# Sum of squares before a norm: two parts on TensorE in place of three, one chunk more on GpSimd

### What is the reference?

```python
def rms_norm(x, g):
    x32 = x.astype(jnp.float32)
    y = x32 * lax.rsqrt(jnp.mean(x32 * x32, axis=-1, keepdims=True) + RMS_EPS)
    return y.astype(x.dtype) * g

for l in range(DEPTH):                                        # DEPTH = 2
    h = rms_norm(x, norm1_g[l]) * (1.0 + sc1) + sh1
    x = x + g1 * token_mixer(h, ...)                          # its last step is "@ w_out"
    h = rms_norm(x, norm2_g[l]) * (1.0 + sc2) + sh2
    x = x + g2 * conv_ffn(h, w_up, conv_w, conv_b, w_down)    # its last step is "@ w_down"
return rms_norm(x, final_g)
```

### What does the change do?

GpSimd squares chunk 6 as well and adds it to its sum, so that its signal comes after chunk 6 in place of chunk 5. ScalarE's square of chunk 6 is gone, and so is the second of the three parts on TensorE (four matmuls of 128 tokens). The first part now stands ahead of the last step of chunk 7's matmuls, where it stood three steps from the end. In GpSimd's queue the square of chunk 6 stands ahead of the next low part of weights (`low(l, 19)` behind `w_out`, `low(l + 1, 0)` behind `w_down` of the first layer).

```diff
@@ -593,7 +593,7 @@
                     g.tensor_tensor(sq[:], xT[:, c8, :], xT[:, c8, :], ALU.mult)
                     pool.drain()
                     g.tensor_tensor(hm[:, 2, :], hm[:, 2, :], sq[:], ALU.add)
-                if c8 == KD - 3:
+                if c8 == KD - 2:
                     pool.drain().then_inc(s_sqa, 1)
                 else:
                     pool.drain()
@@ -687,7 +687,7 @@
                 last.then_inc(s_mixa, 1)
                 for q in range(4):
                     for c8 in (2 * q, 2 * q + 1):
-                        if c8 < KD - 2:
+                        if c8 < KD - 1:
                             square(KD + 2 * KD * l, 2 * l + 1, c8)
                     if q < 3:
                         low(l, 16 + q)
@@ -748,7 +748,6 @@
                 if late is not None:
                     act.wait_ge(s_ag, late)
                 act.wait_ge(s_ss, norm - 1)
-                s.activation(hm[:, 0, :], xT[:, KD - 2, :], ACT.Square).then_inc(s_sql, 1)
                 for a in range(2):
                     part = slice(a * T // 2, (a + 1) * T // 2)
                     if a == 0:
@@ -1677,13 +1676,11 @@
                     for t in range(TT):
                         if i == 0 and t == 0:
                             pe.wait_ge(s_sqa, n)
-                        elif i == 1 and t == 0:
-                            pe.wait_ge(s_sql, 3 * n - 2)
-                        elif i == 2 and t % 2 == 0:
-                            pe.wait_ge(s_sql, 3 * n - 1 + t // 2)
-                        last = m(bank[7][:, t:t + 1], hm[:, (2, 0, 1)[i], t * P:(t + 1) * P], ones[:, 0:1],
-                                 start=i == 0 and t == 0, stop=i == 2, skip_group_check=True)
-                if 2 in parts:
+                        elif i == 1 and t % 2 == 0:
+                            pe.wait_ge(s_sql, 2 * n - 1 + t // 2)
+                        last = m(bank[7][:, t:t + 1], hm[:, (2, 1)[i], t * P:(t + 1) * P], ones[:, 0:1],
+                                 start=i == 0 and t == 0, stop=i == 1, skip_group_check=True)
+                if 1 in parts:
                     last.then_inc(s_ss, 1)
 
             def spread(n):
@@ -1786,10 +1783,8 @@
 
                 for e in range(2):
                     for kk in range(nk):
-                        if e == 1 and kk == nk - 3:
+                        if e == 1 and kk == nk - 1:
                             sum_squares(n, (0,))
-                        if e == 1 and kk == nk - 1:
-                            sum_squares(n, (1,))
                         at = kk * 256 + e * P
                         hi, lo = rhs(kk)
                         ins = three(banks[e], w_hi[:, u % HI, at:at + P], w_lo[:, slot_of(l, u), at:at + P], hi, lo,
@@ -1797,12 +1792,12 @@
                     ins.then_inc(s_used if e else s_half, 1)
                 if n == 2 * L:
                     tokens(0)
-                    sum_squares(n, (2,))
+                    sum_squares(n, (1,))
                     tokens(1)
                 else:
                     pe.wait_ge(s_xu, KD * n + 6)
                     keep_clock(4, spare)
-                    sum_squares(n, (2,))
+                    sum_squares(n, (1,))
                     keep_clock(3, spare)
                     spread(n)
                     keep_clock(6, spare)
```

### Where does the old version spend its time?

How to read it: one execution, slowest core, us unless ns; L and a number is a source line. 1 busy time by engine, 2 the same in 40 slices (tenths; PEclk the granted TensorE clock), 3 DMA queues, 4 the chain that set the end, 5 groups by cost and what they waited for, 6 DMA issues and landing times.

```text
span 1437.8 us, 17612 instructions
## 1 busy us (share of the span) xinstructions
PE 1407.8 (98%) x7086; PEld 1161.9 (81%) x7086; DVE 633.4 (44%) x1068; ACT 518.8 (36%) x690; POOL 660.0 (46%) x306
## 2 busy tenths in 40 slices
PE   6999999999999999999999999999999999999998
PEld 5888878887788888888878888787878888888886
DVE  5856267575644455443141555675442212211131
ACT  5412364561433333321132235455434333333112
POOL 3533225327454555455533522525345545554562
PEclk8999999999999999999999999999999999999999
DMA  9832120124466666664432312100223333323231
GB/s 364 281 102 85 59 81 8 58 91 146 117 188 190 195 189 178 190 202 139 139 112 68 117 60 75 44 1 1 59 60 111 93 88 110 96 88 106 81 107 59
DMA packets 181990, 163.20 MB, mean 114 GB/s; under 512 B 16053, under 2 KB 147605, under 8 KB 181909
## 3 DMA queue, kind: packets, MB, share of 16 engines
q1 hardware_dynamic: 180720, 161.83, 35.9%
q10 hardware_dynamic: 1189, 0.25, 0.1%
HBM read 159.96 MB, written 2.10 MB: 113 GB/s over the span
## 4 chain that ended last, share of the span: by engine, by line
PE 76%; issue 10%; POOL 5%; POOLq 3%; DVE 2%; ACT 1%; DMA 1%; ACTq 0%; DVEq 0%; SPq 0%
PE psum L1704 19%; PE psum L1706 19%; PE psum L1705 19%; PE psum L1739 4%; PE psum L1740 4%; PE psum L1742 3%; POOL w_lo L578 2%; POOLq L659 1%; PE psum L1748 1%; PE psum L1896 1%; POOLq L660 1%; ACT w_hi L769 1%; POOL sqb L663 1%; PE psum L1684 1%; POOL mixt L657 1%
## 5 line engine op out<-in xcount | busy, mean ns | idle before, releaser
L578 POOL TENSOR_TENSOR w_lo<-w_raw,w_hi 128x2048 fp32r<-128x2048 f32 x75 | 346.5, 4621 | 420.5 <-ACT w_hi L769 419.1
L769 ACT ACTIVATE w_hi<-w_raw 128x2048 fp32r<-128x2048 f32 (+2 forms) x103 | 191.0, 1854 | 567.5 <-PE psum L1706 466.8
L1704 PE MATMUL psum<-h_hi,w_hi 128*128 128x512 f32 x928 | 367.3, 396 | 1.4 <-POOL w_lo L578 1.4
L1706 PE MATMUL psum<-h_hi,w_lo 128*128 128x512 f32 x928 | 361.6, 390 | 0.0
L1705 PE MATMUL psum<-h_lo,w_hi 128*128 128x512 f32 x928 | 361.2, 389 | 0.0
L1704 PEld LDWEIGHTS psum<-h_hi,w_hi 128*128 128x128 f32 x928 | 174.5, 188 | 36.5 <-POOL w_lo L578 2.2
L1706 PEld LDWEIGHTS psum<-h_hi,w_lo 128*128 128x128 f32 x928 | 174.2, 188 | 36.7
L1705 PEld LDWEIGHTS psum<-h_lo,w_hi 128*128 128x128 f32 x928 | 174.4, 188 | 34.2
L583 POOL TENSOR_TENSOR w_lo<-w_raw,w_hi 128x1792 fp32r<-128x1792 f32 (+2 forms) x28 | 112.4, 4013 | 134.5 <-ACT w_hi L769 134.5
L1597 DVE SCALAR_TENSOR_TENSOR fy<-psum,par,fy 128x511 f32<-128x511 f32 x44 | 33.0, 750 | 269.3 <-ACT fy L995 269.3
L1704 PE MATMUL psum<-hid_hi,w_hi 128*128 128x512 f32 x352 | 137.8, 392 | 0.0
(11 more groups left out here) (290 smaller groups left out, 1914.8 us busy)
## 6 DMA issues: line engine op xcount, KB each, us to landing
w_raw<-in_ffn_up SPq DMA_DIRECT2D x88, 512.0 KB, 5.0
a_raw<-in_ada_w SPq DMA_DIRECT2D x56, 512.0 KB, 4.7
w_raw<-in_w_in SPq DMA_DIRECT2D x48, 512.0 KB, 4.5
w_raw<-in_ffn_down SPq DMA_DIRECT2D x32, 512.0 KB, 4.3
w_raw<-in_w_out SPq DMA_DIRECT2D x16, 512.0 KB, 4.3
a_raw<-in_ada_w SPq DMA_DIRECT2D x7, 1024.0 KB, 6.3
w_raw<-in_ffn_down SPq DMA_DIRECT2D x16, 384.0 KB, 3.1
a_mqk<-in_ada_w SPq DMA_DIRECT2D x4, 1024.0 KB, 8.7
```

What stands on the lines that cost most here:

```text
L578: g.tensor_tensor(w_lo[:, slot_of(l, u), :], w_raw[:, slot_of(l, u), :], w_hi[:, u % HI, :].bitcast(F32), ALU.subtract).then_inc(s_lo, 1)
L769: s.activation(w_hi[:, u % HI, 0:n], w_raw[:, r, 0:n], ACT.Copy).then_inc(s_hi, 1)
L1704: m(ps, l_hi, r_hi, start=first, stop=False)
L1706: return m(ps, l_lo, r_hi, start=False, stop=last)
```

### What were the times without the change?

| | |
|---|---|
| median of three runs | 1439.31 us (1438.98 to 1440.26) |
| span of the profiled execution | 1437.8 us |
| TensorE matmul busy | 1407.8 us (98%) |
| GpSimd busy | 660.0 us (46%) |
| VectorE busy | 633.4 us (44%) |
| ScalarE busy | 518.8 us (36%) |
| mean granted TensorE clock | 0.996 of full speed |

### Faster or slower?

The kernel needs nearly the same time, 0.38% more.

The change makes the kernel slower: 1445.18 us, the median of five runs (1444.68 to 1446.66), against 1439.31 us; the ratio is 1.0038, 95% interval 1.0027 to 1.0049. The profiled execution spans 1443.0 us, where 1437.8 stood before.

The account below looks back on a forecast made before the run. TensorE was taken to set the pace where the change acts, so work leaving its queue brings the rest forward at four norms: 1439.3 - 3.6 = 1435.7 us, range 1434.8 to 1437.2.

Parts of the forecast that it names:

- One part of the sum costs 0.91 us, four norms bring 3.6 us: At each of four norms TensorE loses one part of the sum, 2.29 - 1.38 = 0.91 us; four give 3.6 us.
- Moving the first part later costs nothing by itself: On TensorE, the first part standing two steps later was forecast to cost nothing: the same matmuls run in another order.
- The signal comes 2.6 us after chunk 6, and the w_out units have more room than the w_down units: In the last w_down unit GpSimd signals at about 1423.5, TensorE asks at 1423.8: no wait; w_out has one step more room.
- The strongest way to the other side is that TensorE waits 1.1 us at each norm: GpSimd starts late or works slower, so TensorE waits 1.1 us per norm against 0.91 saved: 1440.1 us; chance of slower 0.03.

### Why was the prediction wrong?

**The cause.** The kernel became slower because, at the two norms behind w_out, GpSimd could not begin the square that it was newly given. Its queue holds there, ahead of that square, the 4.6 us subtraction that makes the low part of the first up-projection unit. In the first layer GpSimd entered it 0.6 us before chunk 6 was ready, and squared the chunk 3.9 us late (at 357.47 us, where it was in xT at 353.53). TensorE, which now asks for GpSimd's sum one step before the end of its unit, sat idle for 2.5 us there and for 2.8 us in the second layer, and soon after each wait its clock fell to half. With the subtraction put behind the square, and nothing else altered, the kernel took 1435.8 us in place of 1445.2: 3.45 us less than before the change (1439.25 us beside it). That is the shown cause. The Trainium skill, "TensorE: Matmul & The Clock Gate", "Architectural detail: the array is 16× 32×32, not 1× 128×128", calls GpSimd's queue strictly first in, first out on each of its cores; the trace agrees, since the square waited behind the subtraction for 3.9 us with its input ready.

**"One part of the sum costs 0.91 us, four norms bring 3.6 us": right in mechanism and nearly in size.** With the subtraction put behind the square each of the four norms gains 0.83 to 0.92 us in the trace, and the run as a whole 3.45 us. With the w_out norms returned to their old form the two w_down norms alone brought 1.65 us.

**"Moving the first part later costs nothing by itself": right only where its signal is early.** The part was moved to a place where TensorE asks for it with the last three matmuls of the unit still to come, so whatever GpSimd is late by stops the whole rest: 2.5 and 2.8 us at the two norms behind w_out.

**"The signal comes 2.6 us after chunk 6, and the w_out units have more room than the w_down units": this is the step that failed.** The 2.6 us was the length of GpSimd's work, and it held (353.24 to 355.71 us, and a drain, with the subtraction out of the way). But the sum took it that GpSimd would be free when chunk 6 arrives. It was worked out for the last w_down unit, where GpSimd had been idle for 9.2 us in the trace after, and carried over to w_out by counting TensorE's steps, not by reading GpSimd's row there. The prediction even named that row, the subtraction at 352.85 us, and took it for the one that slips behind the square. It is the one in front: the loop places a subtraction behind the squares of chunks 4 and 5, and only the next one behind chunk 6. In the trace of before, the second part of the sum and that next subtraction start at:

```profile
357.94 1.09 PEld L1684 LDWEIGHTS psum<-ones,hm 128*128 128x128 f32 x8
...
364.16 4.59 POOL L578 TENSOR_TENSOR w_lo<-w_raw,w_hi 128x2048 fp32r<-128x2048 f32 x1 [6.73 <-ACT w_hi L769]
```

With that order the sum would have been 352.85 + 4.58 = 357.43 us, plus 2.6 for the square and its addition, 360.0; TensorE asks at 357.94 - 0.91 = 357.0, so a wait of 3.0 us was to be read before the change was run.

**"The strongest way to the other side is that TensorE waits 1.1 us at each norm": the right mechanism with the wrong size and place.** It waited at two norms, and much longer. It also left out the clock. The granted clock was 1.00 up to the end of the idle stretch and fell to 0.50 (1.2 GHz) behind it, for at least 3.0 us in the first layer and 6.0 in the second. With the wait filled by twelve matmuls on constants, whose results nothing uses, at each w_out norm the signal came as late as in the changed kernel, the clock stayed at 1.00, and the kernel took 1441.3 us: 3.9 us less, though it did more. By the traces of those two kernels the clock cost 1.1 us in the first layer and 1.7 in the second. The Trainium skill, "TensorE: Matmul & The Clock Gate", Part 1, says that "the default state is throttled, and activity releases the throttle"; the filled wait agrees, with 1.00 where the empty one had 0.91 and 0.84 over the same stretches.

**The account.** Four norms without a wait gain 3.4 us by the traces. With the waits filled, so that the clock holds, the norms behind w_out lose 2.0 us in the first layer and 2.2 in the second against the kernel before; with the 0.8 us that each should have gained, lateness alone costs 2.8 and 3.0 us. The clock costs another 1.1 + 1.7 = 2.8. So 2.8 + 3.0 + 2.8 - 3.4 = 5.2 us, which is the difference of the two profiled spans (1443.0 - 1437.8); the medians differ by 5.9 us, with an interval of 3.9 to 7.1 that holds it.

### What carries over to other kernels?

Work that moves to an engine with idle time has to be placed in that engine's own queue, at every site: read what the engine is doing when the input arrives, since an instruction that it has begun, here one of 4.6 us, runs to its end. "46% busy" said nothing of that. When a signal moves from a place with room to one just ahead of the consumer's last step, its lateness is paid in full, and on TensorE again in clock; ordering the producer's queue by when each result is wanted made the same change pay.

### What did the runs show of the hardware?

An idle stretch of TensorE of 2.5 us, behind work at full clock, was followed by a granted clock of 0.50 from about 361.0 us, 0.9 us after TensorE had begun to work again, to at least 364.0; at 364.5 it was 1.00 again. Behind the one of 2.8 us the clock stayed at 1.00 for 2.2 us of work and then stood at 0.50 from 1064.5 to 1070.5 us at least. So with nearly the same wait the low stretch was twice as long, and it cost 1.7 us in place of 1.1. Why it lasted longer at one site was not tried.

ScalarE's first square of chunk 7 begins 0.60 us after VectorE's addition starts (358.77 to 359.37, with the subtraction behind the square) where 0.52 us stood before (359.94 to 360.46). This is about what the gain lacks, 0.83 in place of 0.91; ScalarE had squared chunk 6 before and had now been idle for 10.8 us, but whether that is the reason was not tried. At the last norm TensorE comes to this square too late to wait for it, and there the gain is 0.92 us.
